# One f32 gather per expert pair, eleven places for weights, and the first pair's places given back by halves

### What does this kernel compute?

```python
def hier_moe(h, rg_w, rg_b, re_w, re_b, w_gate, w_up, w_down):
    ...
    gp = jax.nn.softmax((ht @ rg_w + rg_b).astype(jnp.float32), axis=-1)
    ...
    top_p, top_i = lax.top_k(jax.nn.softmax(el, axis=-1), TOP_K)
    gates = g_prob[:, None] * top_p / jnp.sum(top_p, axis=-1, keepdims=True)
    ...
    def expert_block(args):
        xr, e = args
        return (jax.nn.silu(xr @ w_gate[e]) * (xr @ w_up[e])) @ w_down[e]

    y = lax.map(expert_block, (xb, block_e)).reshape(n_rows, D).astype(jnp.float32)
    out = jnp.zeros((T, D), jnp.float32).at[row_tok].add(y * row_w[:, None])
```

### What was edited?

- The tokens are scaled by ScalarE alone into one f32 array laid out by chunks; GpSimd has no part in it beyond the power that gives the scale.
- One gather for each pair, of 128 slots: 16 f32 matmuls of 128 columns instead of 32 fp32r matmuls of 256 columns for two pairs. `xg`, `sel`, `y_hi` and `y_lo` have half the size, and the combine is done in two parts, one in front of each half of the down matmuls.
- The space won is an eleventh place for a unit.
- The first pair gives back all its six places by halves.
- The last two down units go to two of the areas, and early loads for the second stage are issued later.

```diff
-        xg = area(0, DC, 2 * P)
-        sel = placed("sel", [P, NT, 2 * P], work_at + 4 * 2048, F32R)
-        hs_hi = placed("hs_hi", [P, NT, DC, P], work_at + 4 * 2560, F32R)
-        hs_lo = placed("hs_lo", [P, NT, DC, P], hs_at, F32R)
...
+        xg = area(0, DC, P)
+        sel = area(1024, NT, P)
...
-                 (xnT.rearrange("p c s -> p (c s)"), area(MOE_END, 3 * BANK), area(BEYOND + UNIT, BANK))]
+                 (xnT.rearrange("p c s -> p (c s)"), area(MOE_END, 3 * BANK), area(BEYOND + UNIT, BANK)),
+                 (area(MOE_END - UNIT, UNIT),)]
...
-                nc.scalar.activation(hs_hi[:, t, :, :], x[:, t, :].rearrange("q (p c) -> q c p", c=DC), ACT.Copy,
-                                     scale=rstd[:, t:t + 1]).then_inc(E("ro_hi"), 1)
-
-        def raw_pool(pool, k, l):
...
-                nc.gpsimd.tensor_scalar(by_chunk(t), x[:, t, :].rearrange("q (p c) -> q c p", c=DC), rstd[:, t:t + 1], None,
-                                        ALU.mult).then_inc(E("ro_lo"), 1)
...
-                nc.gpsimd.tensor_tensor(hs_lo[:, t, :, :], by_chunk(t), hs_hi[:, t, :, :].bitcast(F32),
-                                        ALU.subtract).then_inc(E("n_hs"), 1)
+                nc.scalar.activation(hs[:, t, :].rearrange("q (c p) -> q c p", c=DC), x[:, t, :].rearrange("q (p c) -> q c p", c=DC),
+                                     ACT.Copy, scale=rstd[:, t:t + 1]).then_inc(E("n_hs"), 1)
...
-        def fill_pe(q, b, f):
-
-            for c in (2 * f, 2 * f + 1):
-                dst = bank(b)[:, (c % 2) * 2 * P:(c % 2 + 1) * 2 * P]
-                for t in range(NT):
-                    nc.tensor.matmul(dst, hs_hi[:, t, c, :], sel[:, t, :], start=(t == 0), stop=False)
-                    last = nc.tensor.matmul(dst, hs_lo[:, t, c, :], sel[:, t, :], start=False, stop=(t == NT - 1))
-            last.then_inc(q["xg_ps"], 1)
...
+        def gather_pe(q):
+
+            for b in range(2):
+                for c in range(4):
+                    for t in range(NT):
+                        last = nc.tensor.matmul(bank(GATHER[b])[:, c * P:(c + 1) * P], hs[:, t, (4 * b + c) * P:(4 * b + c + 1) * P], sel[:, t, :],
+                                                start=(t == 0), stop=(t == NT - 1))
+                last.then_inc(q["xg_ps"], 1)
...
-                    if gathered and what == 0 and c == 3:
+                    if gathered and c == 3:
                         last.then_inc(E("half_read"), 1)
...
-            if j == 1 and not final:
-                gather_pe(pe, q, g)
+            if not final:
+                q.wait(pe, "sel", s + 1)
+                gather_pe(q)
             q.wait(pe, "h", s + 1)
...
             if behind(s):
-                combine_pe(pe, q, s - 1)
+                combine_pe(pe, q, s - 1, 0)
...
+                    if n and halves[0] == 0 and behind(s):
+                        combine_pe(pe, q, s - 1, 1)
...
-            sp.wait_ge(E("half_read"), l + 1)
-            for k in range(2):
-                sp.dma_start(units.slot(k)[:, 0:HALF], source(WHEEL + k)[:, 0:HALF]).then_inc(E("half_in"), 16)
...
+            for k in range(0, 6, 2):
+                sp.wait_ge(E("half_read"), 4 * l + k // 2 + 1)
+                for i in (k, k + 1):
+                    sp.dma_start(units.slot(i - k)[:, 0:HALF], source(WHEEL + i)[:, 0:HALF]).then_inc(E("half_in"), 16)
+                sp.wait_ge(used, first + k + 2)
+                for i in (k, k + 1):
+                    sp.dma_start(units.slot()[:, HALF:], source(WHEEL + i)[:, HALF:]).then_inc(loaded[units.n % SLOTS], 16)
+                    units.n += 1
```

More of the change, by code:

```diff
@@ L296, in build @@
         m_sq, krT = area(13824, Q_RANK), area(14208, S)
-        xg = area(0, DC, 2 * P)
-        sel = placed("sel", [P, NT, 2 * P], work_at + 4 * 2048, F32R)
-        hs_hi = placed("hs_hi", [P, NT, DC, P], work_at + 4 * 2560, F32R)
-        hs_lo = placed("hs_lo", [P, NT, DC, P], hs_at, F32R)
[L302 to L307, removed]
+        xg = area(0, DC, P)
+        sel = area(1024, NT, P)
+        e_h = area(1280, BANK)
+        sg = area(1792, BANK)
+        e_hT = area(1792, 4, P)
+        wT = placed("wT", [P, S], work_at + 4 * 2304, F32R)
+        y_hi = placed("y_hi", [P, BANK], work_at + 4 * 2560, F32R)
+        y_lo = placed("y_lo", [P, BANK], work_at + 4 * 3072, F32R)
+        y_end = [placed(f"y_end_{part}", [P, BANK], work_at + 4 * BANK * i, F32R) for i, part in enumerate(("hi", "lo"))]
         MOE_END = 7936
@@ L314, in build @@
         fin = small[0:DC, 300:300 + P]
-        route_at = 5632
+        route_at = 1280
         oh_r = placed("oh_r", [P, 2, NT, N_EXP], work_at + 4 * route_at, F32R)
@@ L331, in build @@
         WHEEL = SLOTS + EX
-        ROUND_OF_EXTRA = MOE_UNITS // WHEEL
-        assert MOE_UNITS % WHEEL in range(SLOTS + 1)
-        assert MOE_END + 3 * BANK <= BEYOND - UNIT - D and BEYOND + UNIT + BANK <= WORK
+        ROUNDS_OF = [len(range(SLOTS + k, MOE_UNITS, WHEEL)) for k in range(EX)]
+        ELSEWHERE = sum(ROUNDS_OF)
+        assert (MOE_UNITS - 4) % WHEEL == SLOTS - 2 and len(extra[0]) == len(extra[1]) == 1
+        assert MOE_END + 3 * BANK <= BEYOND - UNIT - D and BEYOND + UNIT + BANK <= WORK and MOE_END - UNIT >= 3584
         named = {}
@@ L1341, in mla_load @@
                            wq_up[0].rearrange("(c p) n -> p c n", p=P)[:, :, n * 768:(n + 1) * 768])
+            meanwhile(units.n + units.more - 6)
             for n in range(2):
@@ L1821, in part_of, with combine_pe, pair_pe @@
             return chunk_of(w, 2 * c), chunk_of(w, 2 * c + 1)
-        def combine_pe(pe, q, s):
+        def combine_pe(pe, q, s, n, final=False):
             q.wait(pe, "wT", s + 1)
[L1825 to L1845, removed]
+            q.wait(pe, "y_hi", 2 * s + n + 1)
+            q.wait(pe, "y_lo", 2 * s + n + 1)
+            hi, lo = y_end if final and n else (y_hi, y_lo)
+            for t in range(NT):
+                token = slice(t * P, (t + 1) * P)
+                nc.tensor.matmul(bank(COMBINE[n][t]), wT[:, token], hi[:, :], start=True, stop=False)
+                nc.tensor.matmul(bank(COMBINE[n][t]), wT[:, token], lo[:, :], start=False, stop=True).then_inc(q["c_ps"], 1)
+        def pair_pe(pe, q, s, six, meanwhile=None, gathered=None, final=0, units=None):
+            if behind(s):
+                q.wait(pe, "add", 4 * s - 6)
             for what in range(2):
@@ L1848, in pair_pe @@
                 for c in range(DC):
-                    if what == 0 and gathered and c % 2 == 0:
-                        gathered(c)
+                    if what == 0 and c % 4 == 0:
+                        if gathered:
+                            gathered(c // 4)
+                        else:
+                            q.wait(pe, "xg", 2 * s + c // 4 - 1)
                     if what and final and c == 4:
@@ L1862, in pair_pe @@
                     meanwhile()
-            if j == 1 and not final:
-                gather_pe(pe, q, g)
+            if not final:
+                q.wait(pe, "sel", s + 1)
+                gather_pe(q)
             q.wait(pe, "h", s + 1)
+            if behind(s):
+                q.wait(pe, "add", 4 * s - 4)
             for c in range(4):
@@ L1869, in pair_pe @@
             if behind(s):
-                combine_pe(pe, q, s - 1)
+                combine_pe(pe, q, s - 1, 0)
             w = [six(4 + e) for e in range(2)]
             q.wait(pe, "hT", s + 1)
-            for halves in ((0, 1), (2, 3)) if final else ((0, 1, 2, 3),):
-                if halves[0]:
+            for halves in ((0, 1), (2, 3)) if final or gathered else ((0, 1, 2, 3),):
+                if final and halves[0]:
                     pe.wait_ge(E("last_half"), 32 * final)
                 for n in range(2):
-                    if n == 1:
-                        q.wait(pe, "add", 4 * s)
+                    if n and halves[0] == 0 and behind(s):
+                        combine_pe(pe, q, s - 1, 1)
                     for c in halves:
@@ L1884, in pair_pe @@
                         last.then_inc(q["y_ps"], 1)
+                if halves == (0, 1):
+                    last.then_inc(E("half_read"), 1)
         def give(eng, q):
@@ L1899, in pair_act, with rest_dve, add_dve, pair_dve @@
             nc.scalar.activation(e_hT, bank(6, 4, P), ACT.Copy).then_inc(q["hT"], 1)
[L1900 to L1911, removed]
-                nc.vector.tensor_tensor(y_lo[:, half], bank(2 + n), y_hi[:, half].bitcast(F32), ALU.subtract).then_inc(q["y_lo"], 1)
-        def add_dve(dve, q, s):
-            for n in range(2):
-                for t in range(NT):
-                    q.wait(dve, "c_ps", 4 * s + 2 * n + t + 1)
-                    v = x[:, t, n * BANK:(n + 1) * BANK]
-                    nc.vector.tensor_tensor(v, v, bank(COMBINE[n][t]), ALU.add).then_inc(q["add"], 1)
-        def pair_dve(dve, link, q, g, j, l, meanwhile=None, ends=False):
-            s, v = 2 * g + j, nc.vector
```

(182 more changed lines are left out.)

65 lines of the change are left out of this document (27 added, 38 removed).

### What does the profiler show before the change?

One profiled execution on the slowest core, in us unless ns is written; L12 is line 12 of the kernel. 1 busy time (PEld: TensorE's weight loads), 2 busy tenths in 40 slices (PEclk: granted clock), 3 DMA queues, 4 the chain that ended last, 5 costly groups with the idle time before them and its releaser, 6 DMA issues.

```text
span 1846.9 us, 22257 instructions
## 1 busy us (share of the span) xinstructions
PE 1697.7 (92%) x9060; PEld 1107.0 (60%) x9060; DVE 852.5 (46%) x1424; ACT 492.7 (27%) x758; POOL 45.8 (2%) x39
## 2 busy tenths in 40 slices
PE   6988999899998999799999989889889999998897
PEld 5867999897778999644443434336674344343343
DVE  3567777674657777623332313232462333231322
ACT  4445444434435444310000000012331100000101
POOL 0100000000000000300000000000020000000000
PEclk9999999999999999999999999999789999999998
DMA  9424555565534556679999999996247999999995
GB/s 372 164 69 137 205 185 192 185 186 178 187 108 165 184 182 232 257 284 424 424 425 425 425 425 425 425 417 222 114 184 315 422 425 425 426 426 424 426 425 222
DMA packets 115701, 542.33 MB, mean 294 GB/s; under 512 B 5528, under 2 KB 51744, under 8 KB 89120
## 3 DMA queue, kind: packets, MB, share of 16 engines
q1 hardware_dynamic: 115040, 538.73, 73.8%
q10 hardware_dynamic: 576, 2.41, 0.3%
HBM read 540.07 MB, written 1.05 MB: 293 GB/s over the span
## 4 chain that ended last, share of the span: by engine, by line
PE 70%; DMA 20%; DVE 5%; ACT 2%; issue 1%; SPq 1%; POOL 0%; DVEq 0%; ACTq 0%
PE PS L1856 14%; PE PS L633 12%; PE PS L634 11%; PE PS L635 11%; DMA work<-w_up 8%; PE PS L1881 8%; DMA ring<-w_up 7%; DMA ring<-w_gate 4%; PE PS L497 2%; PE PS L1803 2%; PE PS L1804 2%; PE PS L1831 1%; PE PS L1832 1%; DMA ring<-even_w_in 1%; DVE e_w_lo L666 1%
## 5 line engine op out<-in xcount | busy, mean ns | idle before, releaser
L1856 PE MATMUL PS<-ring,work 128*64 128x512 f32 x1280 | 289.3, 607 | 21.5 <-DMA ring<-w_up 17.8
L1856 PEld LDWEIGHTS PS<-ring,work 128*64 128x64 f32 x1280 | 99.9, 140 | 206.8 <-issue 206.5
L1934 DVE SCALAR_TENSOR_TENSOR work<-PS,small,work 128x512 f32<-128x512 f32 x32 | 24.0, 751 | 403.2 <-PE PS L1856 403.2
L1881 PE MATMUL PS<-ring,work 128*64 128x512 f32 x640 | 145.1, 607 | 1.6 <-ACT work L1899 1.6
L1856 PE MATMUL PS<-work 128*64 128x512 f32 x528 | 129.7, 600 | 10.8 <-DMA work<-w_up 8.4
L1912 DVE TENSOR_TENSOR y_lo<-PS,y_hi 128x512 fp32r<-128x512 f32 x64 | 44.3, 692 | 169.2 <-ACT y_hi L1905 169.2
L1899 ACT ACTIVATE work<-PS 128x512 f32<-128x512 f32 x32 | 19.2, 599 | 338.9 <-PE PS L1867 338.9
L1099 DVE TENSOR_TENSOR r_w_lo<-ring,r_w_hi 128x1024 fp32r<-128x1024 f32 x64 | 78.2, 1224 | 65.9 <-ACT r_w_hi L1092 64.7
L1905 ACT ACTIVATE y_hi<-PS 128x512 fp32r<-128x512 f32 x64 | 38.2, 597 | 250.7 <-PE PS L1881 250.7
L633 PE MATMUL PS<-f_x_hi,f_w_gate_hi 128*128 128x256 f32 x352 | 99.9, 284 | 5.4 <-DVE work L1034 3.5
L1092 ACT ACTIVATE r_w_hi<-ring 128x1024 fp32r<-128x1024 f32 x64 | 68.0, 1064 | 120.7 <-PE PS L635 120.7
(11 more groups left out here) (325 smaller groups left out, 3620.3 us busy)
## 6 DMA issues: line engine op xcount, KB each, us to landing
ring<-w_gate SPq DMA_DIRECT2D x40, 2048.0 KB, 33.9
ring<-w_up SPq DMA_DIRECT2D x36, 2048.0 KB, 29.2
ring<-w_down SPq DMA_DIRECT2D x32, 2048.0 KB, 33.5
ring<-ffn_w_up SPq DMA_DIRECT2D x22, 2048.0 KB, 8.5
work<-w_gate SPq DMA_DIRECT2D x12, 2048.0 KB, 27.3
work<-w_down SPq DMA_DIRECT2D x12, 2048.0 KB, 32.1
work<-w_up SPq DMA_DIRECT2D x12, 2048.0 KB, 34.8
ring<-ffn_w_down SPq DMA_DIRECT2D x22, 1024.0 KB, 5.9
```

The lines of the kernel that those rows point to most:

```text
L1856: last = nc.tensor.matmul(PS[CAP * e:CAP * (e + 1), what, :], xg[:, c, at:at + CAP], chunk_of(w[e], c), start=(c == 0), stop=(c == DC - 1))
L1881: last = nc.tensor.matmul(PS[CAP * e:CAP * (e + 1), 2 + n, :], e_hT[:, c, CAP * e:CAP * (e + 1)], part_of(w[e], c)[n], start=(c == 0), sto ...
```

### What were the times without the change?

| What | Value |
|---|---|
| Median of three runs | 1847.81 us (1844.45 to 1849.93) |
| Profiled execution: its time, its span | 1848.74 us, 1846.9 us |
| PE busy | 1697.7 us (92%) |
| DVE, ACT, POOL busy | 852.5, 492.7, 45.8 us |
| HBM read | 540.07 MB |
| GB/s in the slices inside each expert stage | nearly all 422 to 426 |
| Chain that ended last | PE 70%, DMA 20%, DVE 5% |
| First expert stage, first matmul of pair 0 | at 791.26 us |
| Second expert stage, first matmul of pair 0 | at 1388.15 us |

### Faster or slower?

The edit saved 1.3% of the run time.

| | median us | lowest to highest us | ratio to before, 95% interval |
|---|---|---|---|
| before | 1847.73 | 1844.45 to 1849.93 | |
| after | 1822.70 | 1820.24 to 1826.11 | 0.9866 (0.9853 to 0.9879) |

The change takes 25.0 us off, 1.34%. The forecast was 1834 us, with a range of 1825 to 1843.

What follows compares the result with a forecast made beforehand. The weight stream, about 425 GB/s, was taken to bound most of both expert stages. It would finish about 10.5 us earlier per stage, TensorE taking part back; 7 us left, twice, makes 14 us: 1834 us, range 1825 to 1843.

Steps and rivals of the forecast that it cites:

- The weight stream sets the end of each stage: In most of both expert stages weights at about 425 GB/s bound the kernel, 29.6 us per pair; stream's end at 1198.
- An eleventh place costs nothing and is worth one unit, 4.9 us per stage: The stream stands still during routing and first gather, so filling another place there is free and takes 4.9 us off each stage.
- Halves close some 2 us per stage: In the first pair, giving back halves earlier should close a gap of some 2 us in the weight stream.
- Place and halves together 7 us per stage: In the stream of each expert stage, the eleventh place brings 4.9 us and the earlier halves some 2 us.
- The gather: On TensorE, a gather in every pair: 32 records take 3.8 to 4.2 us, every pair 27.2 us, at most 27.6.
- The fear that its weight loads stay in sight: f32 gather's weight loads not hidden: record 0.17 us, pair 28.8, TensorE sets the pace, about 1873 us; slower 0.06.
- The front gains 3.5 us per stage: In routing before pair 0: 3 us from two small DVE operations after TensorE's fillers, 0.5 from the narrower selection.
- TensorE sets the pace at the end and takes 1 to 6.5 us per stage of the gain back: Pair 1 starts at about 818, pair 15 at 1199 to 1204, behind the stream's 1198; 4 to 9.5 us left per stage.

Runs made afterwards that it cites:

- the first trace of the changed kernel: Profiled trace of the changed kernel in its first group of runs, against the kernel before; median 1822.70 us, ratio 0.9866.
- the repeated run: The changed kernel run again unedited, as reference beside the first three edits; 1824.48 us, ratio to the kernel before 0.9865.

### Why was the prediction too small?

**The main cause.** Of the 25.0 us, about half is the front of the two expert stages, from the routing matmuls to the first pair (pair 0), and nearly all of that is that GpSimd no longer makes passes over 128x1024 while VectorE does the routing. With these passes put back alone, writing into an unused area, the kernel took 1836.3 us beside 1824.5 without them: 11.8 us. The other half is the weight stream. With ten places instead of eleven the last pair (pair 15) came 4.0 and 5.3 us later (1832.6 us), and with halves given back for two places only the kernel took 1830.6 us, 6.1 us more, of which 1.4 us is a first gather at a lower clock. With all three undone and the new gather kept it took 1847.6 us, as the kernel before (ratio 1.0003, interval 0.9988 to 1.0018). The passes are worth 12 us, the place 8 to 12 us and the halves 3 to 6 us; the last two share some holes of the stream, so the parts need not add up exactly.

**The weight stream sets the end of each stage: right.** In the first expert stage pair 14 still waited for its up weights until 1177.5 us after the change, and pair 15 began at 1198.1 us. The forecast for the stream was 1198, but that it fits is luck: the front gained more than forecast, and the stretch from pair 0 to pair 15 less.

**An eleventh place costs nothing and is worth one unit, 4.9 us per stage: right in size.** Measured 4.0 and 5.3. The ground given, that the stream stands still while routing and first gather run, held only in part: before the change it ran at 391 GB/s from 775 to 780 us and stood from about 781, and in the second stage after the change it moved 420 GB/s during the first gather.

**Halves close some 2 us per stage: right in size, with a spread.** Without them pair 15 was 1.2 and 3.2 us later.

**Place and halves together 7 us per stage: too much.** The stretch from pair 0 to pair 15 fell from 417.1 and 417.5 us to 412.7 and 412.3, by 4.4 and 5.2 us (5.0 and 4.0 in the first trace of the changed kernel). With both undone and the new gather and combine kept it was 418.9 us in both stages, 1.8 and 1.4 us longer than before. So the added work does take some of the gain of the stream back.

**The gather: right.** Forecast 3.8 to 4.2 us and 27.2 to 27.6 us for a pair; measured 3.77 and 27.2. The fear that its weight loads stay in sight did not come true: 32 records of 128 columns took 0.118 us each.

**The front gains 3.5 us per stage: mis-sized, the larger part of the miss.** It gained 22.0 - 15.7 = 6.3 us in the first stage and 24.3 - 17.3 = 7.0 in the second, in the repeated run of the changed kernel (5.2 and 8.6 in the first). Of the 6.3 and 7.0, 4.3 and 4.6 us came ahead of the gather, and 2.0 and 2.4 us in it. I had counted only the time in which VectorE is held up, less TensorE's filler matmuls, and the narrower selection. Left out was the speed at which the first gather runs. The window 785 to 790 us before had a granted clock of 0.55, so most of it was at the lower of the two levels, 1.2 GHz. In the repeated run the first gather ran at 1.00, that is at 2.4 GHz, and took 3.84 us; with the passes back it took 5.89 us, with a granted clock of 0.63. The low clock stood in a row that I quoted, and I used that row only for the idle DMA. The page "TensorE: Matmul & The Clock Gate" of the Trainium skill, Part 1, says that the clock is halved after TensorE has been idle and comes back with activity. The trace of the kernel before agrees: its lower clock at 785 to 790 us stands behind a wait of 2.8 us in the routing. But the clock is not decided by the passes alone: in two of ten stages without them, one of these in the first trace of the changed kernel, the first gather took 5.3 us at a granted clock of 0.71.

**TensorE sets the pace at the end and takes 1 to 6.5 us per stage of the gain back: the step that failed.** I let pair 1 start at 818 us and so let TensorE reach pair 15 at 1199 to 1204 us, behind the stream. For the first pair I had taken its length before, 27.2 us, and added 3. But that length held 8.78 us of down matmuls of which a part ran at a granted clock of 0.50, behind waits of 1.0 us for VectorE and 0.8 us for ScalarE:

```profile
810.50:812.50 2.00, 2.00 (x8) 0.72 (x6) 0.00 (x0) 0.00 (x0) 0.00 (x0) 0.50 0.97 418
```

The gather now fills the first of these waits; the down matmuls took 7.09 us, and the first pair 28.05 instead of 30.2. With the earlier front pair 1 started at 814.0. From there 14 pairs of 27.2 us lead to 1194.8 us, 3 us ahead of the stream, and TensorE did wait 2.8 us for weights in pairs 13 and 14. So TensorE did not set the pace. The 1.4 to 1.8 us that the added work took back came on the side of the stream: about 0.8 us of them is that the longer first pair gives its places back later, and the rest stays open.

**The sum.** Forecast: 2 x (3.5 + 7 - 3.5) = 14 us. By the repeated run: fronts 6.3 + 7.0, distance to pair 15 4.4 + 5.2, together 22.9, of 24.7 us by its medians. The fronts brought 6.3 us more than forecast, and the distance 2.6 us more, 9.6 instead of 2 x (7 - 3.5). From pair 15 of the second stage to the end another 2.1 us came off (41.2 to 39.2), where I had forecast nothing; here the gate and up matmuls of pair 15 took 15.66 us before and 13.76 after.

**What holds VectorE up.** Shown is that a VectorE operation of 0.2 us takes about 2 us beside a GpSimd subtraction over 128x1024, twice in each stage. With the passes put back, the end of the held operation falls on the end of the pass: the first of two subtractions started at 776.25 us and took about half of the 4.91 us of the two, so until 778.7, and the VectorE operation ended at 776.66 + 2.04 = 778.70. Which operation is hit changed from trace to trace; reductions with one input were not held. The Trainium skill, page "SBUF — State Buffer", section "Who interferes with whom", says that VectorE with two SBUF inputs contends with a GpSimd instruction that reads SBUF, and that the port pair that they share is locked exclusively. The trace agrees for the subtractions. Beside GpSimd's scaling passes, which read SBUF too, VectorE operations with two inputs mostly kept their time (0.36, 0.17 and 0.29 us in one stage), so there it agrees only in part, and why is open.

### What carries over to other kernels?

Look for small operations that take ten times their usual time, and for what another engine does beside them; a pass that nobody waits for can hold up the chain. Where a transfer stream sets the end, an engine's added work costs next to nothing until its waits are used up, except where it delays the first places that the stream waits for. So work out the engine's arrival from traces at full clock and not from a stretch that was slow for another reason. A buffer that stays filled before the stage is worth one transfer; one that is only filled within it plugs holes in the stream, and the two are not the same.

### What was unexpected of the hardware?

- The granted clock can carry a saving in one engine's wait on to TensorE: 3.5 us of VectorE stalls came with 2 us more in the gather (5.89 against 3.84 us for the same 32 records). It does not always: without stalls the gather still took 5.3 us in two of ten cases.
- An f32 record of 128 columns with its weight load took 0.118 us, hardly less than the fp32r record of 256 columns in the kernel before (32 in 4.0 us, 0.125 each). A gather of half the slots thus takes nearly the same time.
- The stretch between the two expert stages, which no edit was meant to touch, took 127.4 to 132.2 us in different traces.
